# Two edits in the attention stage of a hybrid backbone: a rope table loaded once per group, and PSUM evictions on VectorE instead of ScalarE

## The chip, the cores and the metric

The kernel runs as one program on all 8 cores of a Trainium2 chip. Every core works on its own requests and no core waits for another. The metric is the device time in microseconds of the slowest core.

## The reference, cut to what matters

Four layers; layers 0 and 2 have attention mixers, layers 1 and 3 a convolution and a pooling mixer, and every layer ends in an MLP. A core holds 512 context tokens (two sequences of 256) and 2048 latent tokens. The attention mixer B is a latent attention with 8 heads, whose queries and keys carry 32 rotary dimensions each:

```
q_mla = rms_norm(cq, q_norm) @ w_qb            # 8 heads x (64 + 32)
q_mla = concat(q_mla[..., :64], apply_rope(q_mla[..., 64:], cos_b, sin_b))
kr    = apply_rope(kr, cos_b, sin_b)           # 32 rotary dimensions, shared by the heads
k, v  = split(rms_norm(ckv) @ w_kvb)           # 8 heads x (64 + 64)
ob    = softmax(q_mla @ [k, kr].T * 96**-0.5) @ v
```

Latent tokens read their 2048 own keys and 256 cached ones; context tokens read only their own sequence, with no rope. Mixer A is a windowed attention over the same tokens with its own rope table over 64 dimensions.

## The kernel before, in words

Activations lie transposed, features on the 128 partitions, tokens along the free axis, in tiles of 512 tokens (tile 0 context, tiles 1 to 4 latent). A tracker records who wrote and read each buffer and puts a semaphore wait ahead of an instruction wherever its buffer was last touched by another engine or by its own engine (TensorE after TensorE excepted). Nothing is reordered: each engine runs its instructions in the order in which the program emits them. `barrier()` makes every engine, the DMA queues too, wait for all recorded events, weight loads included. DMAs of tables and caches go through SyncE's queue; weight images of 1 MB go through GpSimd's queue into a ring of four slots.

`attn_group(l, grp)` runs twice in layers 0 and 2, for the context group and then for the latent group ("sample"). Its stages:

- Start. Memsets on VectorE; for the latent group five loads of caches into one staging buffer, each followed by a VectorE cast (`load_cast` and L691 to L693). These are emitted ahead of `norm_tile`, whose squares go to ScalarE and TensorE and whose scaling (L477) goes to VectorE.
- Projection, a loop over the tiles of 512 tokens. Six PSUM banks rotate. For each latent tile the rotary key is made first: `load_rope("B")` loads 32 rows into the table `rope_t`, `rope_combine` (L625, L627, L629 on VectorE) uses it; then `load_rope("A")` overwrites the same table, and five further `rope_combine` calls use it.
- A barrier, after which four DMAs fill `rope_t` with the whole table B, 32 partitions for each latent tile. Then mixer A.
- Mixer B, a loop over 8 heads. At each head boundary `kv_tasks` are flushed: `t_init` on VectorE (L899 memset, L900 copy) and, for each key tile, a matmul into a PSUM bank and its eviction into `khb` (L910, 64x512), four small matmuls and their eviction into `vhb` (L923, 128x256). Then `run_attn` goes over 72 items (4 for context): scores (L573) into one of 4 banks, exponential on ScalarE (L586), and three items later the value matmul (L600). After each item `side()` runs one side task on two banks of its own: first the four `q_tasks` of the next head (L940, L941 matmuls; L943 eviction of 64 rows on ScalarE; for latent tokens L947, L949 and L951 on VectorE for the rope rows, all into the query buffer; for context tokens L954 on ScalarE), then `oproj_tasks` (L973 matmul, L486 residual add on VectorE). Output projections are pending in heads 0, 2, 4 and 6; head 7 has no query tasks. Head 0's own query tasks are flushed at once, ahead of its items.

Of the kernel before, what the change touches and what calls it, by code (L numbers as in the profile page):

```python
# [7 lines left out]
F32 = mybir.dt.float32  # L8
BF16 = mybir.dt.bfloat16
# [232 lines left out]
def build_program():  # L242
# [26 lines left out]
    with es:  # L269
# [3 lines left out]
        def sb(name, shape, dt):  # L273
            return es.enter_context(nc.sbuf_tensor(name, list(shape), dt))
# [37 lines left out]
        pt = [sb(f"pt{i}", [128, 512], BF16) for i in range(4)]  # L312
        PT = [Res(f"pt{i}") for i in range(4)]
        rope_t = sb("rope_t", [128, 2, TS], F32)
        ROPE = Res("rope")
        ost_i = [0]
# [306 lines left out]
        def rope_combine(b1, b2, nrows, dst, wres, p0=0):  # L623
            ps = slice(p0, p0 + nrows)
            op("dve", lambda e: e.tensor_tensor(out=tmp[0][ps, :], in0=banks[b1][ps, :], in1=rope_t[ps, 0, :], op=ALU.mult),  # L625
               reads=(BANK[b1], ROPE), writes=(TMP[0],))
            op("dve", lambda e: e.tensor_tensor(out=tmp[1][ps, :], in0=banks[b2][ps, :], in1=rope_t[ps, 1, :], op=ALU.mult),  # L627
               reads=(BANK[b2], ROPE), writes=(TMP[1],))
            op("dve", lambda e: e.tensor_tensor(out=dst, in0=tmp[0][ps, :], in1=tmp[1][ps, :], op=ALU.add),  # L629
               reads=(TMP[0], TMP[1]), writes=wres)  # L630
# [8 lines left out]
        def attn_group(l, grp):  # L639
# [46 lines left out]
            if sample:  # L686
                load_cast(ka[:, ntok:NKg], d_ckT[e_i], 128, NCTX, (KA[nt],))
                load_cast(ckvn[:, ntok:NKg], d_cckvT[e_i], 128, NCTX, (CKV[nt],))
                load_cast(krv[:, ntok:NKg], d_ckrT[e_i], 32, NCTX, (KR[nt],))
                for kt in range(2):  # L690
                    trk.dma("sp", sp_sems.next(), stage[:, 0:128], d_cv[e_i, kt], writes=(STAGE,))  # L691
                    op("dve", lambda e, kt=kt: e.tensor_copy(out=va[:, nlt + kt, 0:64], in_=stage[:, 0:64]), reads=(STAGE,), writes=(VA[nt],))
                    op("dve", lambda e, kt=kt: e.tensor_copy(out=va[:, nlt + kt, 128:192], in_=stage[:, 64:128]), reads=(STAGE,), writes=(VA[nt],))  # L693
# [29 lines left out]
            for lt, t in enumerate(tiles):  # L723
# [44 lines left out]
                if sample:  # L768
                    b1 = balloc()
                    proj(b1, g0, G0, 352, 128)  # L770
                    load_rope("B", t - 1)
                    rope_combine(b0, b1, 32, krv[:, tok], (KR[lt],))
# [119 lines left out]
            def kv_tasks(h):  # L892
# [9 lines left out]
                for t6 in range(nt6):  # L902
                    def t_kv(t6=t6):
# [6 lines left out]
                        op("act", lambda e: e.activation(out=khb[0:64, k0:k0 + n], in_=banks[b0][0:64, 0:n], func=AF.Identity),  # L910
# [5 lines left out]
                        def pe_v2(e):  # L916
# [6 lines left out]
                        op("act", lambda e: e.activation(  # L923
                            out=vhb[:, 4 * t6:4 * t6 + ntb, vcol:vcol + 64],
                            in_=banks[b1][:, 0:ntb * 64].rearrange("p (t c) -> p t c", c=64), func=AF.Identity),
# [5 lines left out]
            def q_tasks(h):  # L931
                qhb, QH = qhbs[h % 2], QHs[h % 2]
                tasks = []
                for lt, t in enumerate(tiles):
                    def t_q(lt=lt, t=t):
# [7 lines left out]
                        op("act", lambda e: e.activation(out=qhb[0:64, tok], in_=banks[b0][0:64, :], func=AF.Identity),  # L943
                           reads=(BANK[b0],), writes=(QH,))
                        if sample:
                            gsl = slice(32 * (t - 1), 32 * (t - 1) + 32)
                            op("dve", lambda e: e.tensor_tensor(out=tmp[0][64:96, :], in0=banks[b0][64:96, :], in1=rope_t[gsl, 0, :], op=ALU.mult),  # L947
                               reads=(BANK[b0], ROPE), writes=(TMP[0],))
                            op("dve", lambda e: e.tensor_tensor(out=tmp[1][64:96, :], in0=banks[b0][96:128, :], in1=rope_t[gsl, 1, :], op=ALU.mult),  # L949
                               reads=(BANK[b0], ROPE), writes=(TMP[1],))  # L950
# [33 lines left out]
            if sample:  # L984
                for g_ in range(4):
                    trk.dma("sp", sp_sems.next(), rope_t[32 * g_:32 * g_ + 32, :, :], d_ropeB[:, :, g_ * TS:(g_ + 1) * TS], writes=(ROPE,))
# [504 lines left out]
```

How the kernel before makes its waits and increments, by code:

```python
    def _wait(self, eng, ev):  # L72
        if ev is None:
            return
        sem, val, src = ev
        if src == "pe" and eng.name == "pe":
            return
        k = id(sem)
        if eng.seen.get(k, 0) >= val:
            return
        eng.seen[k] = val
        eng.h.wait_ge(sem, val)
# [19 lines left out]
    def op(self, ename, fn, reads=(), writes=()):  # L102
        eng = self.E[ename]
        if eng.count >= SEM_LIMIT:
            eng.new_sem()
        self._deps(eng, reads, writes)
        ins = fn(eng.h)
        eng.count += 1
        ins.then_inc(eng.sem, 1)
        ev = (eng.sem, eng.count, ename)
        self._record(ev, reads, writes)
        return ev
# [1 line left out]
    def dma(self, qname, dsem, out, in_, reads=(), writes=()):  # L114
        q = self.Q[qname]
        self._deps(q, reads, writes)
        if dsem.last is not None:
            self._wait(q, dsem.last)
        if dsem.count + 16 > SEM_LIMIT:
            dsem.sem = self.alloc_sem("dma")
            dsem.count = 0
        ins = q.h.dma_start(out=out, in_=in_)
        dsem.count += 16
        ins.then_inc(dsem.sem, 16)
        ev = (dsem.sem, dsem.count, "dma")
        dsem.last = ev
        self._record(ev, reads, writes)
        return ev
```

## Time and profile before

| what | value |
|---|---|
| median of 2 runs | 6685.17 us (6641.96 and 6728.37) |
| profiled execution, own time | 6415.05 us |
| its span on the slowest core (core 2) | 6414.0 us; all cores 6371.0 to 6414.0 |
| mean granted TensorE clock | 0.886 on core 2; 0.886 to 0.893 on all |
| busy on core 2 | TensorE 75%, VectorE 44%, ScalarE 37% |

The profiled execution was 4% shorter than the median of the two timed runs. Sums over rows of the trace are to be held against its 6415 us, and then carried over to the median as a ratio. All rows are of core 2, in microseconds from the start of its span; the latent group of layer 0 runs from about 337 to 1240, that of layer 2 from about 3455 to 4362.

### The profile page before, as it was taken

The page shows a single profiled execution, that of the slowest core. Times are in us where ns is not written, and L with a number is a line of the kernel's source. Part 1 is how long each engine was busy: PE and PEld are TensorE (multiplying, and loading weights), DVE is VectorE, ACT ScalarE, POOL GpSimd, SP SyncE. Part 2 cuts the span into 40 slices and gives each one's busy share as a digit, 9 for nine tenths or more (in the row PEclk, how much of TensorE's full clock was granted, in tenths as well). Part 3 has the DMA queues.
Part 4 walks back from the last instruction along what each step waited for, and adds up shares of the span by engine and source line. Part 5 has one row for each costly group of instructions (what it writes and reads, how often), then busy time and mean ns, then how long its engine had stood idle before and what let it go on. Part 6 is the DMA issues. An engine that isn't in the chain of part 4 may idle for free.

```text
span 6414.0 us, 73600 instructions; the slowest of 8 cores (6371.0 to 6414.0 us)
## 1 busy us (share of the span) xinstructions
PE 4789.7 (75%) x22302; PEld 1999.8 (31%) x22302; DVE 2825.9 (44%) x4062; ACT 2404.3 (37%) x4392; POOL 79.5 (1%) x154
## 2 busy tenths in 40 slices
PE   1466777778887776788845768776988787768887
PEld 0223322234433432334322332222334343323332
DVE  1232333355554443555534324334455534445555
ACT  1445677631114323311134386885111152241112
POOL 0000000000000000000000000000000000000000
PEclk9679988899998887999966899997899998879998
DMA  8211000112220001122221100000222100001111
GB/s 174 39 25 38 1 1 1 20 27 53 53 40 15 7 1 27 27 53 53 40 45 28 41 1 1 1 7 14 53 53 53 28 7 1 14 14 27 27 27 66
DMA packets 36189, 192.95 MB, mean 30 GB/s; under 512 B 4064, under 2 KB 6432, under 8 KB 15584
## 3 DMA queue, kind: packets, MB, share of 16 engines
q0 software_dynamic: 21600, 157.30, 13.3%
q1 hardware_dynamic: 14208, 30.94, 1.5%
q8 instruction: 194, 3.18, 0.2%
q14 instruction: 187, 1.53, 0.1%
HBM read 333.32 MB, written 12.19 MB: 54 GB/s over the span
## 4 chain that ended last, share of the span: by engine, by line
PE 66%; ACT 13%; DVE 9%; issue 6%; DMA 4%; another core or an unknown queue 1%; ACTq 0%; DVEq 0%; SPq 0%; POOLq 0%
PE bank L527 18%; PE bank L511 16%; PE bank L600 6%; PE bank L573 5%; PE bank L1147 4%; ACT arena L479 3%; PE bank L706 3%; PE bank L973 3%; PE bank L1234 3%; DMA ring<-wstream 2%; PE bank L1078 2%; DVE arena L519 2%; ACT ft L516 1%; PE bank L468 1%
## 5 line engine op out<-in xcount | busy, mean ns | idle before, releaser
L486 DVE SCALAR_TENSOR_TENSOR x<-bank,der,x 128x512 f32<-128x512 f32 x1760 | 1302.2, 750 | 608.1 <-PE bank L527 267.2
L527 PE MATMUL bank<-arena,ring 128*128 128x512 bf16 x5120 | 1181.8, 391 | 360.5 <-DVE arena L519 360.5
L511 PE MATMUL bank<-arena,ring 128*128 128x512 bf16 x5120 | 1152.1, 384 | 8.2 <-DMA ring<-wstream 7.3
L516 ACT ACTIVATE ft<-bank 128x512 f32<-128x512 f32 x640 | 380.1, 596 | 2016.8 <-PE bank L511 2002.9
L586 ACT ACTIVATE pt<-bank 128x512 bf16<-128x512 f32 (+3 forms) x1760 | 822.6, 559 | 99.2 <-PE bank L600 72.2
L527 PEld LDWEIGHTS bank<-arena,ring 128*128 128x128 bf16 x5120 | 502.0, 100 | 1040.4 <-issue 514.7
L600 PE MATMUL bank<-pt,arena 128*128 128x512 bf16 (+3 forms) x1760 | 637.7, 366 | 222.5 <-ACT pt L586 215.7
L573 PE MATMUL bank<-arena 128*128 128x512 bf16 (+3 forms) x1760 | 651.3, 375 | 195.7 <-ACT arena L989 87.4
L519 DVE TENSOR_TENSOR arena<-ft 128x512 bf16<-128x512 f32 x640 | 442.9, 692 | 772.9 <-ACT ft L516 766.9
L511 PEld LDWEIGHTS bank<-arena,ring 128*128 128x128 bf16 x5120 | 504.2, 99 | 622.9 <-issue 56.5
L620 DVE TENSOR_TENSOR arena<-bank,ft 64x512 bf16<-64x512 f32 (+1 forms) x192 | 115.2, 600 | 848.1 <-ACT ft L619 846.7
L600 PEld LDWEIGHTS bank<-pt,arena 128*128 128x128 bf16 x1760 | 174.1, 99 | 680.4 <-issue 634.4
L477 DVE TENSOR_TENSOR ft<-x,rstd 128x512 f32<-128x512 f32 x320 | 217.7, 691 | 372.3 <-ACT rstd L474 312.2
L468 PE MATMUL bank<-sq,onesm 128*128 128x512 bf16 x320 | 152.7, 502 | 284.6 <-ACT sq L466 243.9
L466 ACT ACTIVATE sq<-x 128x512 bf16<-128x512 f32 x320 | 183.8, 621 | 477.4 <-PE bank L468 234.2
L1147 PE MATMUL bank<-arena,ring 128*128 128x512 bf16 (+1 forms) x1488 | 292.2, 359 | 71.0 <-DVE ring L1138 68.2
L706 PE MATMUL bank<-arena,ring 128*128 128x512 bf16 x1104 | 279.6, 418 | 35.0 <-ACT arena L479 30.5
L479 ACT ACTIVATE arena<-ft,der 128x512 bf16<-128x512 f32 x320 | 260.2, 813 | 87.1 <-DVE ft L477 60.3
L973 PE MATMUL bank<-arena,ring 128*128 128x512 bf16 x640 | 234.9, 435 | 33.0 <-DVE x L486 13.3
L573 PEld LDWEIGHTS bank<-arena 128*128 128x128 bf16 x1760 | 177.9, 101 | 261.0 <-issue 237.5
L1234 PE MATMUL bank<-arena,ring 128*128 128x512 bf16 x640 | 166.1, 428 | 100.5 <-ACT arena L1221 100.5
L1138 DVE TENSOR_TENSOR ring<-ident_sb,params_sb 128x3968 bf16<-128x3968 bf16 x48 | 204.1, 4287 | 62.0 <-PE bank L1147 61.9
(138 smaller groups left out, 2890.2 us busy)
## 6 DMA issues: line engine op xcount, KB each, us to landing
ring<-wstream POOLq DMA_DIRECT2D x150, 1024.0 KB, 10.2
x<-xT SPq DMA_DIRECT2D x8, 1280.0 KB, 45.3
yT<-ft SPq DMA_DIRECT2D x40, 256.0 KB, 2.1
rope_t<-ropeA SPq DMA_DIRECT2D x8, 512.0 KB, 4.4
rope_t<-ropeB SPq DMA_DIRECT2D x16, 128.0 KB, 3.0
ockvT<-ft SPq DMA_DIRECT2D x2, 256.0 KB, 7.8
okT<-ft SPq DMA_DIRECT2D x2, 256.0 KB, 11.8
ov<-ft SPq DMA_DIRECT2D x2, 256.0 KB, 17.1
```

The lines of the kernel that those rows point to most:

```text
L479: op("act", lambda e, k=k, ti=ti: e.activation(out=dest[:, k, :], in_=tmp[ti][:, :], func=AF.Identity, bias=dv(l, half * 3 + 1, k, grp), s ...
L486: op("dve", lambda e: e.scalar_tensor_tensor(out=xs, in0=banks[b][:, :], scalar=dv(l, half * 3 + 2, j, grp), in1=xs, op0=ALU.mult, op1=ALU ...
L511: ins = e.matmul(banks[b][:, :], lhsT=w1[:, kc * 512 + c * 128:kc * 512 + c * 128 + 128], rhs=hbuf[:, kc, t * TS:(t + 1) * TS], start=(kc ...
L516: op("act", lambda e, b=b, ti=ti: e.activation(out=tmp[ti][:, :], in_=banks[b][:, :], func=AF.Relu), reads=(BANK[b],), writes=(TMP[ti],))
L519: op("dve", lambda e, c=c, ti=ti, hi=hi: e.tensor_tensor(out=h1[hi][:, c, :], in0=tmp[ti][:, :], in1=tmp[ti][:, :], op=ALU.mult), reads=(T ...
L527: ins = e.matmul(banks[b][:, :], lhsT=w2[:, c * 1024 + j * 128:c * 1024 + j * 128 + 128], rhs=h1[hi][:, c, :], start=(c == 0), stop=(c == 3))
L573: ins = e.matmul(banks[sbk][:, 0:n], lhsT=g["k"], rhs=g["q"], start=True, stop=(g["mask"] is None), skip_group_check=True)
L586: op("act", lambda e, sbk=sbk, n=n, pi=pi: e.activation(out=pt[pi][:, 0:n], in_=banks[sbk][:, 0:n], func=AF.Exp, scale=scale), reads=(BANK ...
L600: op("pe", lambda e, g=g, pi=pi, n=n, c0=c0, f=(gi == 0), la=last, ob=ob: e.matmul(banks[ob][:, c0:c0 + n], lhsT=g["v"], rhs=pt[pi][:, 0:n ...
L706: ins = e.matmul(banks[bk][0:ncol, :], lhsT=wt[:, kc * 512 + col0:kc * 512 + col0 + ncol], rhs=ht[:, kc, :], start=(kc == 0), stop=(kc == 7))
L973: ins = e.matmul(banks[b0][:, :], lhsT=wt[:, kc * 512 + jj * 128:kc * 512 + jj * 128 + 128], rhs=srcs[i](tok), start=(i == 0), stop=(i == ...
L1147: ins = e.matmul(banks[cb[c]][:, 0:n], lhsT=dg[:, tap * 128:(tap + 1) * 128], rhs=upad[:, c, p0 + tap - 15:p0 + tap - 15 + n], start=(tap ...
```

## The change

1. Table B has a buffer of its own, `ropeB_all`, filled by four DMAs on SyncE's queue at the start of the latent group, ahead of the cache loads. The four write one tracked resource, so each waits for the one before. The load inside the tile loop and the four loads after the barrier are gone. One of four `pt` buffers, of which three are in use, is dropped.
2. The evictions L910, L923 and L943 are copies on VectorE instead of activations on ScalarE. L954 stays on ScalarE.

```diff
+        ropeB_all = sb("ropeB_all", [128, 2, TS], F32)
+        ROPEB = Res("ropeB")
...
             if sample:
+                for g_ in range(4):
+                    trk.dma("sp", sp_sems.next(), ropeB_all[32 * g_:32 * g_ + 32, :, :], d_ropeB[:, :, g_ * TS:(g_ + 1) * TS], writes=(ROPEB,))
                 load_cast(ka[:, ntok:NKg], d_ckT[e_i], 128, NCTX, (KA[nt],))
...
-                    load_rope("B", t - 1)
-                    rope_combine(b0, b1, 32, krv[:, tok], (KR[lt],))
+                    rope_combine(b0, b1, 32, krv[:, tok], (KR[lt],), tab=ropeB_all, TAB=ROPEB, tp0=32 * (t - 1))
...
-                        op("act", lambda e: e.activation(out=khb[0:64, k0:k0 + n], in_=banks[b0][0:64, 0:n], func=AF.Identity),
+                        op("dve", lambda e: e.tensor_copy(out=khb[0:64, k0:k0 + n], in_=banks[b0][0:64, 0:n]),
...
-                        op("act", lambda e: e.activation(
+                        op("dve", lambda e: e.tensor_copy(
                             out=vhb[:, 4 * t6:4 * t6 + ntb, vcol:vcol + 64],
-                            in_=banks[b1][:, 0:ntb * 64].rearrange("p (t c) -> p t c", c=64), func=AF.Identity),
+                            in_=banks[b1][:, 0:ntb * 64].rearrange("p (t c) -> p t c", c=64)),
...
-                        op("act", lambda e: e.activation(out=qhb[0:64, tok], in_=banks[b0][0:64, :], func=AF.Identity),
+                        op("dve", lambda e: e.tensor_copy(out=qhb[0:64, tok], in_=banks[b0][0:64, :]),
                            reads=(BANK[b0],), writes=(QH,))
...
-            if sample:
-                for g_ in range(4):
-                    trk.dma("sp", sp_sems.next(), rope_t[32 * g_:32 * g_ + 32, :, :], d_ropeB[:, :, g_ * TS:(g_ + 1) * TS], writes=(ROPE,))
```

## Rows read from the trace of the kernel before

**Rows 1.** The page, part 1: busy time by engine over the span.

```profile
PE 4789.7 (75%) x22302; PEld 1999.8 (31%) x22302; DVE 2825.9 (44%) x4062; ACT 2404.3 (37%) x4392; POOL 79.5 (1%) x154
```

**Rows 2.** Timeline at the latent group's start, layer 0: start, us, engine, line.

```profile
337.42 0.35 SPq L122 DMA_DIRECT2D ft<-ckT  x1
...
339.21 1.98 DVE L685 MEMSET arena<- 32x2304 bf16 x1 [0.54 <-issue]
...
341.22 0.29 DVE L386 CAST arena<-ft 128x256 bf16<-128x256 f32 x1
...
344.55 0.63 ACT L474 ACTIVATE rstd<-rstd 128x512 f32<-128x512 f32 x1
...
351.08 1.29 DVE L477 TENSOR_TENSOR ft<-x,rstd 128x512 f32<-128x512 f32 x2
```

**Rows 3.** Timeline of SyncE's queue after the barrier, layer 0.

```profile
549.50 9.58 SPq L122 DMA_DIRECT2D rope_t<-ropeB  x4
```

**Rows 4.** Timeline, projection: tile 1, then tile 4 of layers 0 and 2.

```profile
382.02 18.29 PE L706 MATMUL bank<-arena,ring 128*128 128x512 bf16 x84
...
391.92 0.69 DVE L625 TENSOR_TENSOR ft<-bank,rope_t 128x512 f32<-128x512 f32 x1 [4.38 <-DMA rope_t<-ropeA]
...
508.62 15.66 PE L706 MATMUL bank<-arena,ring 128*128 128x512 bf16 x64
...
525.36 7.07 PE L706 MATMUL bank<-arena,ring 128*128 128x512 bf16 x32 [1.07 <-DVE ft L627]
...
3629.75 15.45 PE L706 MATMUL bank<-arena,ring 128*128 128x512 bf16 x64
...
3648.57 8.75 PE L706 MATMUL bank<-arena,ring 128*128 128x512 bf16 x32 [3.36 <-DVE ft L627]
```

**Rows 5.** Timeline, boundary into head 2 of layer 0.

```profile
862.71 0.75 DVE L900 COPY arena<-arena 32x2304 bf16<-32x2304 bf16 x1
863.56 0.59 ACT L910 ACTIVATE arena<-bank 64x512 bf16<-64x512 f32 x1 [3.06 <-DVE arena L900]
...
864.32 0.58 ACT L910 ACTIVATE arena<-bank 64x512 bf16<-64x512 f32 x1
...
867.09 0.58 PE L573 MATMUL bank<-arena 128*128 128x512 bf16 x1 [0.76 <-ACT arena L910]
```

**Rows 6.** Timeline, query tasks inside head 1 and inside head 2, layer 0.

```profile
809.27 0.58 PE L573 MATMUL bank<-arena 128*128 128x512 bf16 x1 [0.76 <-ACT arena L910]
...
819.53 0.63 PE L573 MATMUL bank<-arena 128*128 128x512 bf16 x1
...
868.64 0.69 DVE L947 TENSOR_TENSOR ft<-bank,rope_t 32x512 f32<-32x512 f32 x1 [5.17 <-PE bank L941]
...
869.36 0.70 DVE L949 TENSOR_TENSOR ft<-bank,rope_t 32x512 f32<-32x512 f32 x1
...
871.01 0.69 DVE L947 TENSOR_TENSOR ft<-bank,rope_t 32x512 f32<-32x512 f32 x1
...
874.95 0.59 PE L973 MATMUL bank<-arena,ring 128*128 128x512 bf16 x1
...
878.96 0.59 PE L973 MATMUL bank<-arena,ring 128*128 128x512 bf16 x1
```

**Rows 7.** Groups of instructions by line and shape: busy, mean ns, idle before.

```profile
L486 DVE SCALAR_TENSOR_TENSOR x<-bank,der,x 128x512 f32<-128x512 f32 x1760 | 1302.2, 750 | 608.1 <-PE bank L527 267.2 <-PE bank L1234 126.7 <-PE bank L973 86.9
...
L620 DVE TENSOR_TENSOR arena<-bank,ft 64x512 bf16<-64x512 f32 x128 | 88.2, 689 | 755.6 <-ACT ft L619 755.6
...
L943 ACT ACTIVATE arena<-bank 64x512 bf16<-64x512 f32 x80 | 47.3, 591 | 130.3 <-DVE arena L951 73.6 <-PE bank L941 43.4 <-DVE arena L1002 11.5
...
L620 DVE TENSOR_TENSOR arena<-bank,ft 64x256 bf16<-64x256 f32 x64 | 27.0, 422 | 92.5 <-ACT ft L619 91.1 <-ACT pt L586 1.0
```

**Rows 8.** Stretches of head 2: busy us by engine, granted clock, DMA.

```profile
867.00:882.00 15.00, 11.90 (x30) 3.31 (x31) 11.18 (x16) 6.89 (x14) 0.00 (x0) 0.63 0.00 1
882.00:925.00 43.00, 37.87 (x160) 11.32 (x159) 21.52 (x31) 37.79 (x70) 0.00 (x0) 1.00 0.01 1
```

More of the change, by code:

```diff
@@ L311, in build_program @@
         stage, STAGE = ft[6], FT[6]
-        pt = [sb(f"pt{i}", [128, 512], BF16) for i in range(4)]
-        PT = [Res(f"pt{i}") for i in range(4)]
+        pt = [sb(f"pt{i}", [128, 512], BF16) for i in range(3)]
+        PT = [Res(f"pt{i}") for i in range(3)]
         rope_t = sb("rope_t", [128, 2, TS], F32)
         ROPE = Res("rope")
+        ropeB_all = sb("ropeB_all", [128, 2, TS], F32)
+        ROPEB = Res("ropeB")
         ost_i = [0]
@@ L621, in normalize, with rope_combine @@
                reads=(BANK[obank], REC) + tuple(extra_reads), writes=wres)
-        def rope_combine(b1, b2, nrows, dst, wres, p0=0):
+        def rope_combine(b1, b2, nrows, dst, wres, p0=0, tab=None, TAB=None, tp0=None):
             ps = slice(p0, p0 + nrows)
[L625 to L628, printed above, removed]
+            if tab is None:
+                tab, TAB, tp0 = rope_t, ROPE, p0
+            ts_ = slice(tp0, tp0 + nrows)
+            op("dve", lambda e: e.tensor_tensor(out=tmp[0][ps, :], in0=banks[b1][ps, :], in1=tab[ts_, 0, :], op=ALU.mult),
+               reads=(BANK[b1], TAB), writes=(TMP[0],))
+            op("dve", lambda e: e.tensor_tensor(out=tmp[1][ps, :], in0=banks[b2][ps, :], in1=tab[ts_, 1, :], op=ALU.mult),
+               reads=(BANK[b2], TAB), writes=(TMP[1],))
             op("dve", lambda e: e.tensor_tensor(out=dst, in0=tmp[0][ps, :], in1=tmp[1][ps, :], op=ALU.add),
@@ L946, in t_q @@
                             gsl = slice(32 * (t - 1), 32 * (t - 1) + 32)
[L947 to L950, printed above, removed]
+                            op("dve", lambda e: e.tensor_tensor(out=tmp[0][64:96, :], in0=banks[b0][64:96, :], in1=ropeB_all[gsl, 0, :], op=ALU.mult),
+                               reads=(BANK[b0], ROPEB), writes=(TMP[0],))
+                            op("dve", lambda e: e.tensor_tensor(out=tmp[1][64:96, :], in0=banks[b0][96:128, :], in1=ropeB_all[gsl, 1, :], op=ALU.mult),
+                               reads=(BANK[b0], ROPEB), writes=(TMP[1],))
                             op("dve", lambda e: e.tensor_tensor(out=qhb[64:96, tok], in0=tmp[0][64:96, :], in1=tmp[1][64:96, :], op=ALU.add),
```

## The prediction

> **What bounds the kernel now.** I read the busy line first, then the timeline at each place that the change touches. TensorE is the busiest engine, at 75% of the span, with VectorE at 44% and ScalarE at 37% [rows 1]. Shares decide nothing here: each edit sits where one engine waits for another, and three kinds of place matter. At the start of a latent group every engine waits for a serial chain of loads and casts. In the projection loop TensorE is continuous in tile 1 (84 matmuls in 18.29 us) while VectorE waits 4.38 us for table A, so that this wait costs nothing [rows 4]. At a head boundary and in the first items of a head of mixer B, short evictions and the rope steps hold TensorE back, and ScalarE's eviction L943 waits for VectorE's L951, 73.6 us in all [rows 7].
>
> **Group start: table B goes ahead of the caches.** Its four loads occupied SyncE's queue for 9.58 us when issued behind one another [rows 3], since each waits for the one before. At the start they stand in front of the first cache load, issued at 337.42; it would be issued near 347.0. That load is not quite what the first cast waits for: the memset before it ends at 339.21 + 1.98 = 341.19, and the cast starts at 341.22 [rows 2]. For the load's own time, from issue to landing, I take 2.4 us, an estimate: a quarter of the 9.58 us for four loads of the same 128 KB, issue included. The first cast moves to about 349.4, which is 8.2 us later. The casts stand on VectorE ahead of the norm's L477, which now starts at 351.08 although the row statistics are ready at 345.18 [rows 2], so there is no slack left and TensorE has nothing else to do. Two latent groups: +16 us (at the most 2 x 9.6 = 19).
>
> **Projection: no B load between two A loads.** Tiles 1 to 3: TensorE ran without a gap over the wait, 0. Tile 4: 96 projections took from 508.62 to 532.43 in layer 0 and from 3629.75 to 3657.32 in layer 2; at the 7.07/32 = 0.221 us of an undisturbed stretch they need 21.2 us [rows 4]. So 2.6 and 6.4 us were lost, in layer 2 partly to a lower clock after the stall (8.75 us for 32). With table A requested as soon as the previous tile's key is combined, some 15 us earlier, it has landed. I take -8 us in all, between -9 and 0 (0 if the barrier's last weight load does not move up with TensorE; that load is released by TensorE's last projection, which is why I take nearly all). The four loads after the barrier are gone: nobody waited for them, 0.
>
> **Price of a VectorE eviction.** No row of before shows a copy out of PSUM on VectorE. The nearest are two-input operations with the same shape out of PSUM: 0.689 us for 64x512 and 0.422 for 64x256 [rows 7]. The lower end is the SBUF cast of 128x256 at 0.29 us [rows 2]; 0.13 us less for 256 elements makes about 0.42 for 512. The upper end is 0.75, the residual add [rows 7]. I take 0.69 and 0.42, because these read PSUM as the copy does. Two independent operations start about 0.08 us closer than they last, so I count 0.61 and 0.34 in a chain.
>
> The casts show what VectorE does from SBUF; no row tells whether it keeps that rate from PSUM. The Trainium skill, VectorE: DVE Perf Modes, section Why PSUM operands drop a tier, says that a float32 operand in PSUM holds the copy to the 1x mode. By that rule the price is the one I took from the rows; with the casts' rate instead, the sum below would be +13 us. No run here shows it yet.
>
> **Head boundary.** ScalarE does a pair L910, L923 in 864.32 - 863.56 = 0.76 us, and the first score matmul follows 3.53 us after the first L910 [rows 5]. On VectorE: four pairs of 0.95, then 0.42 and 0.14 for the signal, 4.36 us. +0.83 us for each of 16 latent heads: +13. At the lower end of the price TensorE's own 0.75 per tile binds: 0. Behind L900 VectorE has nothing else queued here, and nothing is gained from ScalarE, which was waiting for L900 anyway (3.06 us).
>
> **Query tasks.** VectorE is already the slow member: from one L947 to the next are 871.01 - 868.64 = 2.37 us, though TensorE needs only four matmuls per item. The copy adds 0.66, so the cycle is 3.03 (the copy writes the buffer that L951 wrote, so it cannot start earlier). What now waits is whatever needs one of the two side banks, which are free only after L949, and the residual adds queued behind L951. Times below are counted from the head's first score matmul, T.
>
> - Heads 0, 2, 4, 6, with output projections pending. The third of these needs the bank of the first, whose residual add stands behind the fourth L951. Before: 878.96 = T + 11.87 [rows 5, 6]. After: T + 1.55 + 3 x 3.03 + 2.93 = T + 13.57, and 0.75 for the add: T + 14.4. +2.5 us, 8 heads: +20. From there TensorE, at 1.28 us per item, is slower than the 0.75 of an add, so nothing is won back.
> - Heads 1, 3, 5, with nothing after the queries. The fourth query task gets its bank at the second L949's end, T + 6.7. It and the following pairs (0.43 per matmul at the low clock) put the seventh score matmul at T + 9.26; before it was 819.53 - 809.27 = T + 10.26 [rows 6]. Here ScalarE's relief pays: -1.0 us, 6 heads: -6.
> - Head 0's own four queries are flushed with nothing beside them: 4 x 0.66 = +2.6, twice: +5.
>
> Context groups: one 64x512 eviction per head is 0.69 instead of 0.59 on the path, and L954 on ScalarE now waits for a VectorE copy instead of its own engine, another 0.1 or so; 16 heads: +3. The dropped buffer was unused, 0.
>
> **Sum.** 16 - 8 + 13 + 20 - 6 + 5 + 3 = +43 us on 6415: 6458, or +0.67%. With the lower price everywhere (boundary 0, even heads +1.4 each, odd heads -1.5, flush 3, context 0) it is 16 - 8 + 0 + 11 - 9 + 3 = +13. With 0.75 per copy (+7), the full 19 at the start and no gain in tile 4 it is about +61. The profiled execution lies 4% under the median of the two runs, 6685.17, and I carry the ratio over: 6685 x 1.0067 = 6730.
>
> **Rivals.**
> - Relief of ScalarE pays everywhere. For it: the 130 us that ScalarE idled before L943, and 47 us of work [rows 7]. Then an item with a query would cost its four matmuls at 0.43, 1.7 us instead of 2.37, for 56 tasks: -37 in place of +14. Total -8, 6407 in the profile, 6677 in the measure. Against it: VectorE's chain is longer than ScalarE's and shares the banks. Chance 0.12.
> - The loads at the start are hidden, because the barrier before lets SyncE's queue run ahead. Then 6442, measured 6713. Against it: the first cache load is issued at the same instant as the other engines resume [rows 2]. Chance 0.08.
> - Slower, by the clock. The granted clock was 0.63 over 867 to 882 and 1.00 over 882 to 925 [rows 8], and it rose when TensorE had its items back to back. If the longer waits (bank held until 3.03 us later each) keep it at the low level, 1.2 GHz, through the output projections, each such item costs 1.28 instead of 0.66 us: 0.62 x 30 items x 8 heads = +149. Total 6607, measured 6885, +3%. It decides only if the clock does not rise after the fourth query task; against it, TensorE's work behind that point is unchanged, and it rose there in every head. Chance 0.07.
>
> **How the numbers follow.** My forecast has 0.73. All cases but the clock lie within 2%, which is about what a measurement of this kernel can tell from no change. The bounds give 6699 to 6750 in the measure; the two runs of before lie 43 us to either side of their median, and that scatter of a median of few runs is the larger part, some 60 us: 6635 to 6810, which takes in the first two rivals. Slower by over 2% gets the clock's 0.07 and a little for scatter, faster only scatter.
>
> **What would show it.** VectorE copies out of PSUM with about 690 ns for 64x512; no wait for table A in the projection loop; the first cast about 8 us after the group's first load was issued before; from one L947 to the next 3.0 us inside heads; the third output projection of head 2 at T + 14.4; the first score matmul 4.4 us after L900's end. The prediction is wrong if copies take near 0.4 us, if output projections do not wait for residual adds, or if the mean granted clock moves by more than 0.01.

## The result and the profile after

The changed kernel took 1.0083 times as long as the kernel before, with a 95% interval from 1.0048 to 1.0119. Within 2% this is no change, and the interval still lies wholly on the slower side. On the 6415 us of the profiled execution of before it means +53 us, where the forecast had +43. The median of all its runs is 6742.22 us (14 runs); the chip gives a die a lower clock in some executions, which scatter up to 7250 us, and the ratio leaves these out. That this median lies near the 6730 of the forecast therefore says little. Its profiled execution took 6453.69 us.

First the cores of the changed kernel. The slowest core of before was core 2 and that of after is core 0; I compare core 2 with core 2.

```profile
core 2: 6417.4 us, clock 0.887
...
die 0 (median of its cores): 6440.3 us, clock 0.885
die 1 (median of its cores): 6435.0 us, clock 0.886
```

Before, both dies had a median of 6393.0 us, so the profiled executions differ by 47 and 42 us. The busy line of core 2, the answer to [rows 1]:

```profile
PE 4752.8 (74%) x22302; PEld 1990.9 (31%) x22302; DVE 2968.5 (46%) x4334; ACT 2293.3 (36%) x4120; POOL 79.5 (1%) x154
```

VectorE took 272 instructions and 143 us more, ScalarE 272 and 111 us less. TensorE has the same number of instructions. The price of the new copies, in the view by line and form of core 2 (busy us, mean ns, idle before them):

```profile
L949 DVE CAST arena<-bank 64x512 bf16<-64x512 f32 x80 | 54.6, 683 | 43.8 <-PE bank L947 38.7
...
L916 DVE CAST arena<-bank 64x512 bf16<-64x512 f32 x80 | 54.1, 676 | 3.6 <-PE bank L913 0.5
...
L929 DVE CAST arena<-bank 128x256 bf16<-128x256 f32 x80 | 32.4, 405 | 0.0
```

L949 is the query copy (L943 before), L916 the key copy (L910), L929 the value copy (L923). The forecast had 0.69 and 0.42 us. The same view of core 0 has a VectorE cast that reads 512 elements per partition from SBUF:

```profile
L388 DVE CAST poolw_sb<-ft 128x512 bf16<-128x512 f32 x2 | 0.9, 426 | 1.3 <-DMA ft<-poolw 1.3
```

That is 0.43 us against 0.68 for the same number of elements per partition out of PSUM. By the rule quoted ahead of the result from the Trainium skill, VectorE: DVE Perf Modes, section Why PSUM operands drop a tier, the float32 source in PSUM is what makes the difference; the trace agrees, with 0.68 against 0.43 us.

The timeline of core 2 at the latent group's start in layer 0, the answer to [rows 2] and [rows 3]:

```profile
338.52 9.09 SPq L122 DMA_DIRECT2D ropeB_all<-ropeB  x4
...
347.66 0.58 SPq L122 DMA_DIRECT2D ft<-ckT  x1
...
350.18 0.29 DVE L388 CAST arena<-ft 128x256 bf16<-128x256 f32 x1 [7.88 <-DMA ft<-ckT]
...
360.60 1.28 DVE L479 TENSOR_TENSOR ft<-x,rstd 128x512 f32<-128x512 f32 x2
```

VectorE now waits 7.88 us for the first cache load, behind four table loads that take 9.09 us together. From the first issue to the first cast are 11.66 us where it was 3.80, and to the norm's multiply 22.08 where it was 13.66.

The timeline of core 2 into head 2 and through it, the answer to [rows 5] and [rows 6]. T, the first score matmul, is 874.85 here:

```profile
868.67 1.02 DVE L905 MEMSET arena<- 128x1152 bf16 x1 [0.30 <-issue]
...
870.58 0.68 DVE L916 CAST arena<-bank 64x512 bf16<-64x512 f32 x1
...
871.52 0.67 DVE L916 CAST arena<-bank 64x512 bf16<-64x512 f32 x1
...
874.85 0.59 PE L575 MATMUL bank<-arena 128*128 128x512 bf16 x1 [0.99 <-DVE arena L916]
...
876.40 0.68 DVE L949 CAST arena<-bank 64x512 bf16<-64x512 f32 x1 [1.49 <-PE bank L947]
...
879.42 0.68 DVE L949 CAST arena<-bank 64x512 bf16<-64x512 f32 x1
...
889.31 0.58 PE L979 MATMUL bank<-arena,ring 128*128 128x512 bf16 x1
...
938.26 1.02 DVE L905 MEMSET arena<- 128x1152 bf16 x1 [0.19 <-issue]
```

A pair of key and value copies takes 0.94 us; from the first key copy to T are 4.27 us (3.53 before); from query copy to query copy 3.02 us (2.37 before, read at L947); the third output projection comes at T + 14.46 (forecast T + 14.4). The head lasts 69.59 us from its memset to the next one. Before it lasted 65.71, as the view by stretches says. After its comma each row has busy us of TensorE, its loads, VectorE, ScalarE and GpSimd, then the granted clock; first core 2 before, then after:

```profile
861.66:927.37 65.71, 52.24 (x207) 15.96 (x207) 35.15 (x50) 49.34 (x94) 0.00 (x0) 0.90 0.00 1
```

```profile
868.67:938.26 69.59, 53.03 (x207) 16.34 (x207) 42.24 (x65) 43.91 (x80) 0.00 (x0) 0.85 0.00 1
```

To see where the 8 cores agree I took the starts of the groups and heads from each core's trace. A group starts here with its first VectorE memset, a head with the memset of `t_init`. The table has the median over the cores of the time between two of them, in us, for layers 0 and 2, the difference to before summed over both, and what the forecast had for the same stretch.

```
stretch                                before           after           sum of diff.  forecast
group start to the norm's multiply     13.46  13.49     22.71  22.79    +18.6         +16
rest of the projection, to the barrier 200.2  199.5     198.2  197.3     -4.2          -8
head 0                                 98.43  97.75    104.46 104.08    +12.4         +12
heads 2, 4, 6 (mean of three)          65.49  65.18     69.63  69.61    +25.7         +20
heads 1, 3, 5 (mean of three)          57.64  57.44     55.88  55.95     -9.8          -1
head 7 and what follows it             103.01 101.79   104.16 102.90     +2.3          +2
context groups (8 heads each)                                            +6.1          +3
together                                                                +51           +44 (stated as +43, rounded)
```

The stretches that the edits touch give +51, in line with the ratio's +53. The rest of the profile gives about -6: MLP and convolution stages, which no edit here touches and which together moved by -10 to +3 us in the versions below that ran at the clock of before. Spans of single versions are therefore read together with the sum over their two latent groups.

### The profile page after: what moved, and what is told of

It reads as the page before. It is cut to its first block, busy times and chain, and to the rows that moved or that the text cites. A ratio compares the mean times of both kernels' runs of the same rounds, so it can differ in the third digit from the quotient of the medians.

```text
span 6452.6 us, 73019 instructions; the slowest of 8 cores (6417.4 to 6452.6 us)
## 1 busy us (share of the span) xinstructions
PE 4722.2 (73%) x21893; PEld 1993.8 (31%) x22302; DVE 2968.6 (46%) x4334; ACT 2294.3 (36%) x4120; POOL 79.5 (1%) x154
## 4 chain that ended last, share of the span: by engine, by line
PE 64%; ACT 12%; DVE 10%; issue 7%; DMA 5%; another core or an unknown queue 2%; ACTq 0%; DVEq 0%; SPq 0%; POOLq 0%
PE bank L529 18%; PE bank L513 15%; PE bank L602 6%; PE bank L575 5%; PE bank L1150 4%; PE bank L713 3%; ACT arena L481 3%; DMA ring<-wstream 3%; PE bank L979 3%; PE bank L1237 3%; PE bank L1081 2%; DVE arena L521 2%; ACT ft L518 1%; PE bank L470 1%
## 5 line engine op out<-in xcount | busy, mean ns | idle before, releaser
L529 PE MATMUL bank<-arena,ring 128*128 128x512 bf16 x5008 | 1162.4, 388 | 373.8 <-DVE arena L521 352.4
L513 PE MATMUL bank<-arena,ring 128*128 128x512 bf16 x5017 | 1130.2, 381 | 12.7 <-DMA ring<-wstream 6.2
L575 PE MATMUL bank<-arena 128*128 128x512 bf16 (+3 forms) x1726 | 637.5, 374 | 225.2 <-ACT arena L992 96.4
L602 PE MATMUL bank<-pt,arena 128*128 128x512 bf16 (+3 forms) x1718 | 620.6, 365 | 173.6 <-ACT pt L588 165.3
L513 PEld LDWEIGHTS bank<-arena,ring 128*128 128x128 bf16 x5120 | 501.0, 98 | 610.5 <-issue 17.8
L713 PE MATMUL bank<-arena,ring 128*128 128x512 bf16 x1081 | 274.2, 414 | 32.2 <-ACT arena L481 30.5
L979 PE MATMUL bank<-arena,ring 128*128 128x512 bf16 x624 | 234.9, 442 | 61.4 <-DVE ft L955 28.0
L1237 PE MATMUL bank<-arena,ring 128*128 128x512 bf16 x624 | 164.1, 428 | 103.0 <-ACT arena L1224 101.6
```

Source lines behind the costliest of these rows:

```text
L513: ins = e.matmul(banks[b][:, :], lhsT=w1[:, kc * 512 + c * 128:kc * 512 + c * 128 + 128], rhs=hbuf[:, kc, t * TS:(t + 1) * TS], start=(kc ...
L529: ins = e.matmul(banks[b][:, :], lhsT=w2[:, c * 1024 + j * 128:c * 1024 + j * 128 + 128], rhs=h1[hi][:, c, :], start=(c == 0), stop=(c == 3))
L575: ins = e.matmul(banks[sbk][:, 0:n], lhsT=g["k"], rhs=g["q"], start=True, stop=(g["mask"] is None), skip_group_check=True)
L602: op("pe", lambda e, g=g, pi=pi, n=n, c0=c0, f=(gi == 0), la=last, ob=ob: e.matmul(banks[ob][:, c0:c0 + n], lhsT=g["v"], rhs=pt[pi][:, 0:n ...
L713: ins = e.matmul(banks[bk][0:ncol, :], lhsT=wt[:, kc * 512 + col0:kc * 512 + col0 + ncol], rhs=ht[:, kc, :], start=(kc == 0), stop=(kc == 7))
L979: ins = e.matmul(banks[b0][:, :], lhsT=wt[:, kc * 512 + jj * 128:kc * 512 + jj * 128 + 128], rhs=srcs[i](tok), start=(i == 0), stop=(i == ...
```

## The experiments

The theory in its first form: VectorE's chain per query (three rope steps, now a copy too) holds the two side banks, so the copy's 0.66 us is paid once for each query in the heads that have output projections waiting, and four serialized loads at the group start are paid in full. The rivals: the added time is the clock's, not the queue's; the two edits act on each other; the relief of ScalarE counts and something else costs more.

### The two halves alone: rope_only and evict_only

rope_only is the changed kernel with L916, L929 and L949 put back on ScalarE. evict_only is the kernel before with this edit in three places:

```diff
-op("act", lambda e: e.activation(out=qhb[0:64, tok], in_=banks[b0][0:64, :], func=AF.Identity),
+op("dve", lambda e: e.tensor_copy(out=qhb[0:64, tok], in_=banks[b0][0:64, :]),
```

> Only the table edit: the four loads of table B at the start of the latent group, all evictions on ScalarE as before. Theory (the loads stand on the start's serial chain): group start to the first norm multiply 22.7 us instead of 13.5 in both latent groups, tile 4 of the projection 1 to 4 us shorter, nothing else moved; median span over the cores +10 to +17 us. Rival (the loads are hidden at the start, the whole loss is in the evictions): start 13.5 us as before, span -3 to -8 us.

> Only the evictions on VectorE, table B loaded as before. Theory (VectorE's chain and the side banks): head 0 +6 us, heads 2, 4, 6 +4 each, heads 1, 3, 5 -1.5 each, head 7 +1, context groups +3 each, the start and the projection unchanged; span +28 to +37 us, and with the other half the sum is the +44 of the full change. Rival (the two edits lean on each other, the shifted start costs in the heads): less than +20.

Measured, medians of the dies: rope_only

```profile
die 0 (median of its cores): 6413.0 us, clock 0.890
die 1 (median of its cores): 6398.0 us, clock 0.892
```

and evict_only

```profile
die 0 (median of its cores): 6420.8 us, clock 0.888
die 1 (median of its cores): 6426.3 us, clock 0.888
```

Over all eight cores' medians this is +12 and +33 us; together 45, and the change has +44.6 by the same reading. The timed runs of evict_only give a ratio of 1.006 [1.004, 1.008]; rope_only has no ratio. Stage by stage nothing overlaps: rope_only has the late start (23.0 and 22.6 us to the norm's multiply) and heads within 0.7 us of before; evict_only has the early start (13.7 and 14.3) and the heads of the change (head 0 +6.1 and +6.8; heads 2, 4, 6 +3.5 to +4.5; heads 1, 3, 5 -0.8 to -3.0). The two edits add up, and neither needs the other.

### Which of the copies: q_only and kv_only

q_only is the kernel before with only the query copy on VectorE (the diff above), kv_only the same with only the key and value copies there:

```diff
-op("act", lambda e: e.activation(out=khb[0:64, k0:k0 + n], in_=banks[b0][0:64, 0:n], func=AF.Identity),
+op("dve", lambda e: e.tensor_copy(out=khb[0:64, k0:k0 + n], in_=banks[b0][0:64, 0:n]),
...
-op("act", lambda e: e.activation(out=vhb[:, 4 * t6:4 * t6 + ntb, vcol:vcol + 64], in_=..., func=AF.Identity),
+op("dve", lambda e: e.tensor_copy(out=vhb[:, 4 * t6:4 * t6 + ntb, vcol:vcol + 64], in_=...),
```

> Only the query eviction L943 on VectorE. Theory: four copies of 0.68 us lengthen VectorE's chain; head 0 +5 us (2.6 in the flush, 2.5 in its items), heads 2, 4, 6 +2.5 to +3.5 each, heads 1, 3, 5 -1 to -2.4 each, head 7 0: span +10 to +20. Rival (relief of ScalarE pays, 130 us of its idle time stood before L943): heads 1 to 6 each 2 us or more shorter, span -15 to -37.

> Only the key and value evictions L910 and L923 on VectorE. Theory: a pair takes VectorE 0.95 us and ScalarE 0.76, so every latent boundary is 0.8 us longer, whatever follows in the head, 16 times, and 0.1 in each context head: span +13 to +17, all heads alike. Rival (ScalarE, free of them, starts the exponentials sooner): 0 or less.

q_only: head 0 +7.5 and +6.9 us (+5 expected), heads 2, 4, 6 between +2.5 and +4.2, heads 1, 3, 5 between -1.9 and -2.6, head 7 -0.9 and +1.0. Its granted clock was 0.81 to 0.88 in the mean of a core, against 0.89 before, and in part in the heads too, so its span is not read and its heads need a second witness. kv_only: dies at 6413.6 and 6411.8, 19 us over before, above the +13 to +17 expected; the sixteen latent heads were between 0.04 us shorter and 1.7 us longer, some 11 us longer together where 13 had been forecast, and not all alike. The second witness is the difference of evict_only and kv_only, both at a clock of 0.89: +3.7 us in the mean of heads 2, 4, 6 and -2.5 in that of heads 1, 3, 5, against +3.4 and -2.1 in q_only. So the boundary's price is real and small, and the pattern of the change, even heads slower and odd heads faster, is the query copy's alone.

### The dose: q_twice

The query copy stands on VectorE twice, one behind the other, the second overwriting the first with the same values.

```diff
+op("dve", lambda e: e.tensor_copy(out=qhb[0:64, tok], in_=banks[b0][0:64, :]),
+   reads=(BANK[b0],), writes=(QH,))
 op("dve", lambda e: e.tensor_copy(out=qhb[0:64, tok], in_=banks[b0][0:64, :]),
```

> The query eviction on VectorE, and issued twice, everything else as before: a dose of the same cost. Theory (VectorE's chain per query is what sets the heads' first items): against the single copy another 0.66 us for each of four links, so head 0 +5 more (12 in all), heads 2, 4, 6 +2.5 more (+6 in all), heads 1, 3, 5 about +1.3 more (-1 in all). Rival (the loss is a fixed one, of the signal between engines or of the place in the order): the second copy costs nothing more outside head 0's flush.

Head 0 came to +12.3 and +11.6 us, heads 2, 4, 6 to +5.6 to +6.5, heads 1, 3, 5 to -0.1 to +0.7, all against before. Against q_only, the second copy costs another 4.8 us in head 0, and 2.6 in the mean of the even heads and of the odd ones as well, near the 2.7 of four copies. For the odd heads only 1.3 more had been expected. So each 0.68 us of VectorE work per query appears in the head's length. That is a fact about VectorE's time, and it does not say yet whether the query chain or the residual adds behind it are what ends last.

### Order without the copy: q_split

The tile that receives a query is written in its lower rows by the copy and in rows 64 to 96 by the rope steps. Before, both claimed the same resource QH, so that L943 on ScalarE waited for L951 (73.6 us in all) [rows 7]. q_split leaves the copy on ScalarE and gives its rows a resource of their own, which the score matmuls also wait for:

```diff
+            QLs = [Res("ql0"), Res("ql1")]
...
 op("act", lambda e: e.activation(out=qhb[0:64, tok], in_=banks[b0][0:64, :], func=AF.Identity),
-   reads=(BANK[b0],), writes=(QH,))
+   reads=(BANK[b0],), writes=(QL,))
...
-q=qhb[:, q0:q0 + TS], K=KH, Q=QH,
+q=qhb[:, q0:q0 + TS], K=KH, Q=QH, Q2=QL,
```

> The query eviction stays on ScalarE, but its 64 rows are tracked apart from the 32 rope rows of the query buffer, so that L943 no longer waits for VectorE's L951. Theory (that wait only hurts where no bank and no residual add is behind VectorE): heads 1, 3, 5 -2 to -3 us each, heads 0, 2, 4, 6 unchanged within 0.5, since their third output projection still waits for VectorE; span -12 to -18. Rival (ScalarE's 74 us of waiting for L951 lie on the path everywhere): heads 2, 4, 6 shorter by 2 us too, span below -25.

Heads 1, 3, 5 were 2.6 to 4.0 us shorter than before, more than in the change (0.9 to 3.0). The granted clock was 0.81 and 0.86 on the two dies, so this run alone would prove little: of the even heads only layer 2 is worth a look, and there they stood still (-0.2 to +0.6). late_split below repeats the edit at a clock of 0.893, with 3.7 to 4.0 us in the odd heads and -1.1 to +0.6 in the even ones. What the odd heads gain in the change therefore needs no lighter ScalarE: with ScalarE's work as it was, taking away the wait across the engines gives more (3.9 us a head) than moving the copy does (2.1 in q_only). Whether the lighter ScalarE adds anything beside it was not tested.

### Loads behind the caches, and the copy where it pays: rope_late and mixed

rope_late is rope_only with its four loads issued after the cache loads. mixed is rope_late with the query copy on VectorE in heads 1, 3, 5 only.

```diff
-for g_ in range(4):
-    trk.dma("sp", sp_sems.next(), ropeB_all[32 * g_:32 * g_ + 32, :, :], d_ropeB[:, :, g_ * TS:(g_ + 1) * TS], writes=(ROPEB,))
 load_cast(ka[:, ntok:NKg], d_ckT[e_i], 128, NCTX, (KA[nt],))
...
+for g_ in range(4):
+    trk.dma("sp", sp_sems.next(), ropeB_all[32 * g_:32 * g_ + 32, :, :], d_ropeB[:, :, g_ * TS:(g_ + 1) * TS], writes=(ROPEB,))
```

> Only the table edit, with the four loads of table B behind the cache loads instead of ahead of them. Theory (their place in SyncE's queue is the whole cost): group start to the first norm multiply 13.5 us as before, tile 4 still about 1.2 us shorter, span -2 to -6 us. Rival (a table of its own costs by itself, or table A now comes late behind four loads): projection 2 us or more longer in tile 1, span 0 or more.

> Table B loaded behind the caches, key and value evictions on ScalarE, the query eviction on VectorE only for the queries made during heads 1, 3 and 5, which have no output projections. Theory: heads 1, 3, 5 -2.2 us each, all others as before, start as before, tile 4 -1.2: span -14 to -20. Rival (gains in the odd heads are given back in the heads after them): -2 to -6.

rope_late: 13.5 and 14.9 us to the norm's multiply (22.7 in the change), 34.0 for tile 4, heads within 0.8 us of before, dies at 6373.4 and 6378.9, some 14 us under before. Only 4 of the 14 lie in the latent groups, which fits the -2 to -6 expected; the others are in stages that the edit leaves alone. The 14.9 of layer 2 is inside what the cores of before show there (13.3 to 16.6). So the loss of the table edit is the place of its loads. mixed: heads 1, 3, 5 shorter by 1.7 to 3.7 us, heads 2, 4, 6 between -0.6 and +0.7, dies at 6368.5 and 6365.8, 25 us under before, of which the latent groups have 16 (-14 to -20 expected).

### The theory falls: evict_spaced

If the loss in the even heads came from the four query tasks standing in front of the output projections, it should go when queries are spread: one at every third item of the stream, projections between. The rival was that VectorE's total work up to the last residual add sets the head, in which case the order changes nothing.

```diff
-if side_q:
+side_n[0] += 1
+if side_q and (not sample or side_n[0] % 3 == 1):
     side_q.pop(0)()
```

on top of evict_only.

> All evictions on VectorE as in the change, table B loaded as before, and in latent heads a query task only at every third item, so that VectorE's chain of 3.03 us has three items of TensorE to run beside. Theory (the loss in heads 2, 4, 6 is the backlog on VectorE in front of banks and residual adds, not the copies themselves): these heads go from +4.3 us to between -3 and +1, heads 1, 3, 5 stay near -2.4, head 0 keeps its flush and falls to about +3; span -15 to 0. Rival (a copy out of PSUM on VectorE costs wherever it stands): heads 2, 4, 6 still +3 or more.

In heads 2, 4, 6 the rival held: they stayed at +2.9 to +5.1 us although the queries were spread. Elsewhere spreading paid, with every copy still on VectorE: head 0 fell from +6.1 and +6.8 us in evict_only to +2.7 and +3.3, as the theory had it, and heads 1, 3, 5 from -0.8 to -3.0 down to -4.8 to -5.6, where the theory had seen no change. The median span over the cores was 6391 us, 2 under before and 35 under evict_only. This lies inside the -15 to 0 of the theory, but for another reason than the one given: the even heads gave none of it. VectorE's timeline in head 2, core 2 of evict_spaced (L945 is the query copy, L486 the residual add):

```profile
867.78 1.02 DVE L901 MEMSET arena<- 128x1152 bf16 x1 [0.30 <-issue]
...
889.77 0.68 DVE L945 CAST arena<-bank 64x512 bf16<-64x512 f32 x1 [0.26 <-PE bank L943]
...
892.73 6.93 DVE L486 SCALAR_TENSOR_TENSOR x<-bank,der,x 128x512 f32<-128x512 f32 x10
...
901.51 11.07 DVE L486 SCALAR_TENSOR_TENSOR x<-bank,der,x 128x512 f32<-128x512 f32 x16
```

Of before, core 2, the same stretch, and the view by stretches from the first query step to the last add but one (TensorE, its loads, VectorE, ScalarE, GpSimd, then the clock):

```profile
882.02 8.31 DVE L486 SCALAR_TENSOR_TENSOR x<-bank,der,x 128x512 f32<-128x512 f32 x12 [0.33 <-PE bank L973]
...
895.90 7.65 DVE L486 SCALAR_TENSOR_TENSOR x<-bank,der,x 128x512 f32<-128x512 f32 x11 [0.26 <-PE bank L600]
...
868.60:902.60 34.00, 29.20 (x107) 8.78 (x106) 30.39 (x44) 23.68 (x42) 0.00 (x0) 0.86 0.00 1
```

And of after, core 2:

```profile
890.00 0.75 DVE L488 SCALAR_TENSOR_TENSOR x<-bank,der,x 128x512 f32<-128x512 f32 x1 [0.18 <-PE bank L979]
...
892.56 0.75 DVE L488 SCALAR_TENSOR_TENSOR x<-bank,der,x 128x512 f32<-128x512 f32 x1 [0.53 <-PE bank L979]
893.84 7.66 DVE L488 SCALAR_TENSOR_TENSOR x<-bank,der,x 128x512 f32<-128x512 f32 x11 [0.53 <-PE bank L979]
...
903.35 11.08 DVE L488 SCALAR_TENSOR_TENSOR x<-bank,der,x 128x512 f32<-128x512 f32 x16
```

Once TensorE's clock is up, adds follow one another at 0.69 us (11.08/16) with no idle time: VectorE was busy for 30.39 of 34.00 us, 89%, already before. TensorE was busy for 29.20 of them, 86%, so this row alone does not say which of the two binds. The last add ends 41.89 us after the head's memset before (895.90 + 7.65 - 861.66), 45.76 in the change (903.35 + 11.08 - 868.67) and 44.79 in evict_spaced (901.51 + 11.07 - 867.78). The rest of the head, from there to the next memset, is 23.8 us in all three (65.71, 69.59 and 68.62 less these). The constant itself proves nothing about VectorE: four queries and 32 projections fill 36 of the 72 items in each version, and the other 36 take TensorE 0.66 us each. What points at VectorE is how the time up to the last add follows its work. The table has means over heads 2, 4 and 6, both layers and all cores, in us; the stretch goes from T to the end of the last add, and the clock is the granted one over the whole head (late_split and best_pool follow below):

```
version        head   clock   stretch   VectorE busy   VectorE idle   TensorE busy
before         65.4   0.90    36.1      31.3           4.9            31.0
late_split     65.4   0.89    36.1      31.3           4.8            30.7
evict_spaced   69.2   0.90    39.2      34.1           5.1            30.5
after          69.6   0.86    39.6      34.2           5.4            31.9
q_twice        71.4   0.86    42.2      36.7           5.5            31.7
best_pool      60.9   0.92    31.5      28.4           3.1            28.9
```

From before to evict_spaced VectorE's work grew by 2.8 us (four copies, 0.72 us from start to start, are 2.9) and the stretch by 3.1, with TensorE's clock and work as they were; the boundary adds 0.75 ahead of T. That leaves neither the clock nor TensorE's pace as the cause there. In the change the clock fell to 0.86 as well, yet its heads are only 0.4 us longer than those of evict_spaced. So heads 2, 4, 6 are as long as VectorE needs for its last residual add, plus the 36 items behind it.

### What follows for a version: late_split, late_split_spaced, best_pool

late_split joins rope_late and q_split. late_split_spaced adds the spreading of evict_spaced.

> The step between the last two versions: table B loaded behind the caches, all evictions on ScalarE, the 64 query rows tracked apart from the rope rows. Theory: the parts add up, start as before, tile 4 -1.2, heads 1, 3, 5 -3.8 each, heads 2, 4, 6 and 0 as before: span -20 to -35. Rival (they overlap): above -15.

> The same with a query task only at every third item of a latent head. Theory (in heads 0, 2, 4, 6 the four queries in a row are VectorE's 2.37 us each against TensorE's 1.7): these heads another 2 to 3 us shorter each, heads 1, 3, 5 near as before; span -35 to -55, ratio 0.991 to 0.995. Rival (TensorE at its low clock binds these items anyway): heads 2, 4, 6 unchanged, span as without the spacing.

late_split: heads 1, 3, 5 shorter by 3.7 to 4.0 us, heads 2, 4, 6 between -1.1 and +0.6, dies at 6356.0 and 6360.1, 36 us under before, of which the latent groups have 29 (-20 to -35 expected). late_split_spaced is inconclusive: the granted clocks were 0.79 and 0.85 on the two dies in its profile, and its 11 executions (6480 to 7128 us) gave no ratio.

best_pool takes the rival at its word and takes VectorE work out of the even heads: on top of late_split the rope sum goes to GpSimd, with two pairs of temporaries in turn, and queries are spread in heads 0, 1, 3, 5 only.

```diff
-op("dve", lambda e: e.tensor_tensor(out=qhb[64:96, tok], in0=tmp[0][64:96, :], in1=tmp[1][64:96, :], op=ALU.add),
-   reads=(TMP[0], TMP[1]), writes=(QH,))
+op("pool", lambda e: e.tensor_tensor(out=qhb[64:96, tok], in0=ft[f0][64:96, :], in1=ft[f0 + 1][64:96, :], op=ALU.add),
+   reads=(FT[f0], FT[f0 + 1]), writes=(QH,))
```

with f0 = 4 * (lt % 2), and the products written to the same two tiles.

> Table B behind the caches, evictions on ScalarE with the query rows tracked apart, query tasks at every third item in heads 0, 1, 3 and 5 only, and the rope sum L951 on GpSimd, from two alternating pairs of buffers. New theory (in heads 2, 4, 6 VectorE is the bound from the first query to the last residual add, wherever the queries stand): taking 4 x 0.78 us off VectorE makes these heads 2.5 to 3.5 us shorter than before; heads 1, 3, 5 -4 to -6, head 0 -3; span -50 to -75, ratio 0.988 to 0.993. Rival (TensorE's own pace binds the output projections): heads 2, 4, 6 within 1 us of before, span -35 to -45. A slow sum on GpSimd would show as heads 1, 3, 5 longer than with the split alone.

It is faster than before by less than 2%, with the interval wholly on the faster side: a ratio of 0.992 [0.990, 0.994], and

```profile
die 0 (median of its cores): 6338.3 us, clock 0.893
die 1 (median of its cores): 6333.8 us, clock 0.894
```

some 56 us under before. Heads 2, 4, 6 are shorter by 4.1 to 4.9 us (2.5 to 3.5 expected), head 0 by 5.9 and 5.2 (3 expected). Heads 1, 3, 5 are shorter by 2.9 to 3.6, which misses the 4 to 6 expected: 3.2 in the mean against 3.9 in late_split. That is the sign that the expectation had named for a slow sum on GpSimd. VectorE's timeline in head 2 of its core 2:

```profile
858.33 1.02 DVE L908 MEMSET arena<- 128x1152 bf16 x1 [0.30 <-issue]
...
871.36 11.08 DVE L488 SCALAR_TENSOR_TENSOR x<-bank,der,x 128x512 f32<-128x512 f32 x16
883.53 0.68 DVE L622 TENSOR_TENSOR arena<-bank,ft 64x512 bf16<-64x512 f32 x1 [1.08 <-ACT ft L621]
884.24 11.07 DVE L488 SCALAR_TENSOR_TENSOR x<-bank,der,x 128x512 f32<-128x512 f32 x16
```

The last add ends 36.98 us after the memset, 4.91 earlier than before, and the head lasts 60.82 us: 23.84 behind the add once more. The relation holds in the direction of gain too. Over all cores (last row of the table) VectorE had 2.9 us less work, near the sum's 4 x 0.7, and 1.7 us less idle time than in late_split. Not shown is where the 1.7 comes from; the clock was granted higher (0.92 in the mean against 0.89, 0.94 over this head of core 2).

## Why the prediction was nearly right, by its steps

**The total** was forecast at +0.67% and measured at +0.83% [0.48, 1.19]; it rests on terms that were off by up to 9 us, on both sides. By the table above the terms that came out dearer than forecast add up to some 16 us, and the odd heads came out 9 us cheaper; that the total is off by only 7 to 10 us is in part luck.

**Price of a copy.** 0.69 and 0.42 forecast, 0.68 and 0.405 measured. Right, and the two-input operations out of PSUM were the right rows to go by.

**Group start, +16.** Measured +18.6. The mechanism was right; the size was low by 1 us in each layer. The first cast moved by 7.9 us on core 2, as forecast (8.2), and by 8.8 and 9.0 in the median of the cores; the norm's multiply moved by 8.4 on core 2 and by 9.3 in the median. The full length of the table loads, 9.1 to 9.6 us, would have been the better figure.

**Tile 4, -8.** After the odd heads this is the term that was sized worst. Up to the barrier the whole projection behind the start gave back 4.2 us, of which tile 4 itself has 2.4: the time from the last matmul of tile 3 to that of tile 4 went from 35.3 and 35.2 us in the median of the cores to 34.0 and 34.1. The wait is gone, as core 2 of after shows for both layers:

```profile
515.92 22.01 PE L713 MATMUL bank<-arena,ring 128*128 128x512 bf16 x96
...
3643.75 22.57 PE L713 MATMUL bank<-arena,ring 128*128 128x512 bf16 x96
```

Two things made the forecast too large. Without the wait the 96 projections take 22.0 and 22.6 us and not the 21.2 that were scaled from 32 of them, so that of the 2.6 us in layer 0, a loss that seven of the eight cores had, only about 1.3 came back. And the 6.4 us of layer 2 were core 2's and two others' (39.1 to 40.3 us for the tile, against 34.9 to 35.2 on the other five). There a stall read on one core was counted as if all eight had it.

**Head boundary, +0.83.** Measured +0.74 at head 2 (4.27 against 3.53 us), with a pair at 0.94; kv_only has 0.7 in the mean of sixteen heads. Right, a little high.

**Heads 2, 4, 6, +3.3 with the boundary.** Measured +4.3 in the mean. The chain up to the third output projection was right to a tenth (T + 14.46 against T + 14.4, query cycle 3.02 against 3.03). The step that failed is "From there TensorE, at 1.28 us per item, is slower than the 0.75 of an add, so nothing is won back". This holds for the few items at TensorE's low clock only. In head 2 of before the adds ran freely from the fifth on, at 882.02 us; after, from the sixth on, at 893.84. From there TensorE's item is the shorter one (0.66 us) and VectorE's add at 0.69 sets the pace up to the last of 32 adds. The difference adds up on core 2: the third add came 0.74 + 2.59 = 3.33 us later after the memset; the next three took 3 x 1.28 = 3.84 us instead of 882.02 + 0.69 - 879.66 = 3.05 (879.66 is the third add of before), another 0.79; and before had a wait of 0.26 us further on that after has not. That is 3.86 us, and the head grew by 3.88. The reason given was also wrong as a guide to a repair: had the backlog of queries in front been the cause, evict_spaced would have removed it.

**Heads 1, 3, 5, -0.2 with the boundary.** Measured -1.6 in the mean. The direction was right and the size was not: over the six heads this term is off by 9 us, the most of all. With no residual adds behind the queries the wait of L943 for L951 counts here, as q_split and late_split show. The seventh score matmul of head 1 came at T + 8.14 instead of the forecast T + 9.26, and the clock rose sooner, as two rows of core 2 after show (T is 819.99):

```profile
826.83 0.38 PE L946 MATMUL bank<-arena,ring 128*128 128x512 bf16 x1 [1.23 <-DVE ft L955]
...
828.13 0.38 PE L575 MATMUL bank<-arena 128*128 128x512 bf16 x1
```

A matmul takes 0.38 us where it is 0.59 at the low level. The granted clock came up for good at T + 5.4 and the first short matmul follows at T + 6.8; before, it was up from T + 4.1 to T + 7.5, then low again, and up for good from T + 14.3. In heads 3 and 5 it came up for good at T + 10.1 to 10.7 on all cores, against T + 13.1 to 14.4 before. The working held the clock fixed over the head.

**Head 0 and head 7.** +5.9 and +0.8 forecast, +6.2 and +1.1 measured. Right.

**Context groups, +3.** Measured +6.1. "Another 0.1 or so" for L954's wait was too little: on core 2 of after it waits for the VectorE copy 24.9 us in all, in 16 instructions. How much of that lies on the path is not shown. The two context groups were 4.2 us longer in kv_only and 3.0 in q_only, and moved by 1 to 4 us in versions that leave them alone.

```profile
L960 ACT ACTIVATE arena<-bank 32x512 bf16<-32x512 f32 x16 | 9.4, 587 | 70.2 <-PE bank L575 45.2 <-DVE arena L949 24.9
```

**The rivals.** Relief of ScalarE everywhere did not come: the price was VectorE's. Loads hidden at the start: excluded by the 7.88 us wait. The clock that stays low: it did so longer in the even heads, but not to the head's end. It came up for good at T + 17.8 to 19.1 instead of T + 13.4 to 15.4, and the mean over these heads fell from 0.90 to 0.86; evict_spaced shows that without this fall they are 0.4 us shorter. In the odd heads it rose sooner, and over the whole span the mean moved from 0.886 to 0.887 on core 2 and fell by at most 0.008 on the others.

## What to carry to other kernels

Before an eviction moves to another engine, find what that engine is doing until the last result of the stage, not only what it waits for at the place of the edit: VectorE showed 44% over the span and 89% in the stretch that set the even heads, and there each copy was paid in full. Where two engines write different rows of one tile, look first whether they wait for one another only because the bookkeeping takes the tile as one thing; without that wait the odd heads gained more here than by the move. Spreading the query tasks helps where VectorE has slack (head 0 and the odd heads) and does nothing where it has none. A table that is loaded once should still be queued behind the loads that the next instruction waits for, and a stall should be read on all cores before it is counted as a gain.

## What the runs showed of the hardware

- VectorE casts 64x512 from PSUM in 0.68 us and 128x256 in 0.405, against 0.59 on ScalarE for 64x512; from SBUF it takes 0.43 us for 512 elements per partition.
- The rope sum (32x512, both inputs in SBUF) takes 1.26 us on GpSimd, where the profile's durations are rough, and 0.68 on VectorE. The row is core 0's of best_pool:

```profile
L962 POOL TENSOR_TENSOR arena<-ft 32x512 bf16<-32x512 f32 x64 | 80.6, 1260 | 1043.2 <-DVE ft L960 661.3 <-PE bank L575 269.4 <-PE bank L602 110.2
```

- Four loads of 128 KB, each waiting for the one before, held SyncE's queue for 9.09 us on core 2; in the median of the cores the first cache load was issued 9.9 and 10.2 us behind the first table load. The first cast moved by 8.8 and 9.0 us, and the norm's multiply by 9.3.
- TensorE's granted clock is at its low level for a part of every head's beginning. With the longer VectorE chain of the change it came up for good sooner in heads 3 and 5 (10.1 to 10.7 us behind T instead of 13.1 to 14.4) and later in heads 2, 4, 6 (17.8 to 19.1 instead of 13.4 to 15.4). What decides it stays open; no run was made for it.
